# Adding the relative bias inside the score matmuls, from a Hankel tile with its rows reversed

**Profile.** The page is one execution under the profiler, slowest core; times in us unless marked ns, Lnnn a source line. Parts: engine busy times, 40 slices in busy tenths (PEclk is TensorE's granted clock), DMA queues, the critical chain, the costliest instruction groups (busy, mean ns, idle before and its releaser), DMA issues.

```text
span 1392.0 us, 18964 instructions
## 1 busy us (share of the span) xinstructions
PE 1309.6 (94%) x7701; PEld 627.5 (45%) x7701; DVE 377.3 (27%) x840; ACT 249.1 (18%) x406; POOL 61.1 (4%) x102
## 2 busy tenths in 40 slices
PE   6999968969996999999999999999999999999997
PEld 5676447748743334333343334333333333343333
DVE  3001685421325222122221222112222122221223
ACT  2010212220214112111111112111121111111112
POOL 2004220210000000000000000000000000000000
PEclk9999979989998999999999999999999999999999
DMA  9999774596863999999999999999999999999994
GB/s 342 372 352 340 272 268 151 171 366 249 317 286 141 362 428 429 429 429 429 428 428 428 428 428 429 429 429 429 428 428 429 427 429 429 429 429 428 428 428 168
DMA packets 57642, 517.41 MB, mean 372 GB/s; under 512 B 5567, under 2 KB 6807, under 8 KB 32240
## 3 DMA queue, kind: packets, MB, share of 16 engines
q1 hardware_dynamic: 50000, 493.68, 86.2%
q0 software_dynamic: 7280, 22.61, 5.1%
q10 hardware_dynamic: 336, 0.76, 0.2%
HBM read 513.50 MB, written 49.87 MB: 405 GB/s over the span
## 4 chain that ended last, share of the span: by engine, by line
PE 56%; DMA 35%; DVE 6%; issue 1%; ACT 1%; POOL 0%; SPq 0%; DVEq 0%; ACTq 0%
PE psum L572 54%; DMA weights<-in_w_gate_up 34%; PE psum L575 2%; DMA weights<-in_w_mem_kv 1%; DMA weights<-in_cache_mem_kv 1%; DVE qk L1397 1%; DVE weights L1094 1%; DVE samp L1098 0%; DVE weights L1090 0%; DVE samp L1092 0%; DVE pair L1243 0%; DVE x L1425 0%; ACT th L1565 0%; POOL weights L515 0%; DVE kvt L1289 0%
## 5 line engine op out<-in xcount | busy, mean ns | idle before, releaser
L572 PE MATMUL psum<-weights,wsp 128*64 128x512 f32 x2048 | 487.5, 602 | 12.4 <-DMA weights<-in_w_gate_up 10.9
L572 PE MATMUL psum<-weights,merged 128*64 128x512 f32 (+2 forms) x1152 | 272.8, 595 | 1.5 <-issue 1.5
L572 PEld LDWEIGHTS psum<-weights,wsp 128*64 128x64 f32 x2048 | 129.3, 136 | 255.5 <-issue 203.0
L1368 DVE TENSOR_TENSOR hT<-psum,hT 128x264 f32<-128x264 f32 x256 | 98.8, 428 | 514.8 <-PE psum L572 514.8
L572 PE MATMUL psum<-hT,weights 128*128 128x264 f32 x704 | 164.8, 391 | 1.2 <-DVE pair L1243 0.9
L572 PEld LDWEIGHTS psum<-weights,merged 128*64 128x64 f32 (+2 forms) x1152 | 89.7, 140 | 156.3 <-issue 154.6
L572 PEld LDWEIGHTS psum<-hT,weights 128*128 128x128 f32 x704 | 133.5, 192 | 28.8 <-DVE pair L1243 4.5
L1626 ACT COPY bT<-psum 128x264 f32<-128x264 f32 x33 | 12.5, 380 | 476.5 <-PE psum L575 476.5
L572 PE MATMUL psum<-bT,merged 64*128 64x264 f32 x512 | 91.6, 435 | 0.0
L1397 DVE TENSOR_SCALAR qk<-psum,lowest 128x512 f32<-128x512 f32 x64 | 48.0, 751 | 158.3 <-PE psum L572 154.8
L572 PEld LDWEIGHTS psum<-bT,merged 64*128 64x128 f32 x512 | 38.5, 184 | 103.8 <-issue 103.8
(11 more groups left out here) (270 smaller groups left out, 708.5 us busy)
## 6 DMA issues: line engine op xcount, KB each, us to landing
weights<-in_w_gate_up SPq DMA_DIRECT2D x128, 2048.0 KB, 24.6
weights<-in_w_down SPq DMA_DIRECT2D x64, 2048.0 KB, 22.9
out<-in_cache_win_kv SPq DMA_DIRECT2D x8, 4094.0 KB, 22.9
weights<-in_w_in SPq DMA_DIRECT2D x13, 2048.0 KB, 16.4
out<-in_cache_win_kv SPq DMA_DIRECT2D x2, 4088.0 KB, 19.9
weights<-in_cache_mem_kv POOLq DMA_DIRECT2D x14, 512.0 KB, 7.7
weights<-in_cache_win_kv POOLq DMA_DIRECT2D x42, 128.0 KB, 5.2
weights<-in_w_mem_kv SPq DMA_DIRECT2D x2, 2048.0 KB, 17.8
```

The lines of the kernel that those rows point to most:

```text
L572: return nc.tensor.matmul(out, lhsT, rhs, start=start, stop=stop, **kw)
L1368: V.tensor_tensor(acc[:, c, :], p_a[j % 2][part], acc[:, c, :], ALU.add).then_inc(s_acc, 1)
```

**Starting point.**

| what | value |
| --- | --- |
| median of 3 runs | 1393.76 us (1393.2 to 1398.73) |
| the profiled execution: its own time | 1393.76 us |
| its span in the profile | 1392.0 us |
| TensorE busy | 1309.6 us (94%) |
| VectorE busy | 377.3 us (27%) |
| ScalarE busy | 249.1 us (18%) |
| DMA moved | 517.41 MB, mean 372 GB/s |
| chain that ended last | PE 56%, DMA 35%, DVE 6% |

**Reference program.**

```python
steps = np.arange(blk)[:, None] + blk - np.arange(2 * blk)[None, :]
mask = ((steps >= 0) & (steps <= reach))[None] & (key_idx >= 0)
bias = jnp.transpose(bias_table[t5_bucket(np.clip(steps, 0, reach) * dilation)], (2, 0, 1))
logits = jnp.einsum('brnqhc,brnkhc->brnhqk', qb, kb).astype(jnp.float32) / math.sqrt(hd)
logits = jnp.where(mask[:, None], logits + bias.astype(jnp.float32), NEG_INF)
lse = jax.nn.logsumexp(logits, axis=-1)
p = jnp.exp(logits - lse[..., None])
out = jnp.einsum('brnhqk,brnkhc->brnqhc', p.astype(v.dtype), vb)
```

**Patch.** The gather of `hank` reads the rows in DRAM with a stride of one element, so its partitions lie in reversed order, and the 128 copies are not made. A reversed identity `flip` is added to the constants. In each B unit and head TensorE multiplies `flip` by the head's part of `hank` into PSUM, and the product of queries and keys accumulates on it. VectorE's addition goes away; the maximum and the exponential read PSUM. The next scores wait for the exponential in place of the addition, as all units share one PSUM tile for scores.

```diff
--- before.py
+++ after.py
@@ -73,15 +73,16 @@
 
 def shape_constants():
 
-    c = np.zeros((P, 3 * P + 3 + E + NS), np.float32)
+    c = np.zeros((P, 4 * P + 3 + E + NS), np.float32)
     c[:, 0:P] = np.eye(P)
     c[:, P:2 * P] = np.triu(np.ones((P, P)))
     c[:, 2 * P:3 * P] = np.triu(np.ones((P, P)), 1)
-    c[:, 3 * P] = c[:, 3 * P + 1] = 1
-    c[:NS, 3 * P + 2] = 1
-    c[np.arange(P), 3 * P + 3 + np.arange(P) % E] = 1
+    c[:, 3 * P:4 * P] = np.eye(P)[::-1]
+    c[:, 4 * P] = c[:, 4 * P + 1] = 1
+    c[:NS, 4 * P + 2] = 1
+    c[np.arange(P), 4 * P + 3 + np.arange(P) % E] = 1
     for n in range(P // E):
-        c[n * E + E - NS + np.arange(NS), 3 * P + 3 + E + np.arange(NS)] = 1
+        c[n * E + E - NS + np.arange(NS), 4 * P + 3 + E + np.arange(NS)] = 1
     hank = np.zeros((REL_BUCKETS + 1, NG, HANK), np.float32)
     dist = 2 * P - 1 - np.arange(HANK)
     for g, (window, dilation) in enumerate(PAIRS):
@@ -240,12 +241,12 @@
         bT_all = sb("bT", [P, HPG * NT])
         bT = bT_all[:, 0:2 * NT].rearrange("p (j t) -> p j t", j=2)
         lnw = bT_all[:, 0:1024].rearrange("p (a c) -> p a c", a=2)
-        sq = sb("sq", [P, 3 * P + 3 + E + NS])
-        quarters = sq[:, 3 * P + 3:3 * P + 3 + E]
+        sq = sb("sq", [P, 4 * P + 3 + E + NS])
+        quarters = sq[:, 4 * P + 3:4 * P + 3 + E]
         expert_row = quarters[0:PARTS * E, :]
-        sample_sum = sq[:, 3 * P + 3 + E:]
-        ident, triu, before = sq[:, 0:P], sq[:, P:2 * P], sq[:, 2 * P:3 * P]
-        valid = sq[:, 3 * P:3 * P + 3]
+        sample_sum = sq[:, 4 * P + 3 + E:]
+        ident, triu, before, flip, valid = (sq[:, 0:P], sq[:, P:2 * P], sq[:, 2 * P:3 * P], sq[:, 3 * P:4 * P],
+                                            sq[:, 4 * P:4 * P + 3])
         ones = sb("ones", [P, P])
         pick_b = sb("pick_b", [PARTS * E, NS], BF16)
         wspT = sb("wspT", [P, AG, P])
@@ -334,7 +335,6 @@
         spread_b = [w[:, 0:BW] for w in wide]
         spread_c = bank[3]
         rel_rows = nc.dram_tensor("rel_rows", [NG, HPG, HANK], F32)
-        rel_copies = nc.dram_tensor("rel_copies", [NH, P, HANK], F32)
 
 
         s_sq, s_vecr, s_wsp, s_rel, s_sels, s_lnw, s_bsp, s_w00 = (sem("in_" + n) for n in (
@@ -351,13 +351,12 @@
             "ones", "vec", "wspT", "rel_aug", "hrow", "sbias", "xn", "memn", "memT", "xT", "kcT", "kvc", "q", "k", "v", "ktok", "qc",
             "qs", "vts", "sdiag", "selfb", "sk", "va", "vraw", "uT", "aT", "sexp", "sprob", "parmax", "bs", "cs", "th", "merged",
             "masks", "posm", "bexp", "lgs")}
-        s_hcopy = sem("hankel_copied")
         s_hstore, s_hank, s_kv_in, s_kv_used, s_out = sem("hankel_stored"), sem("in_hankel"), sem("kv_in"), sem("kv_used"), sem("out")
         s_kvin = [sem(f"kv_in{n}") for n in range(KEYS)]
         s_qzero, s_qhi, s_qrest, s_qmid, s_qlow, s_qspread, s_qspreadc, s_qread = (
             sem("sample_q_" + n) for n in ("zeroed", "high", "rest", "mid", "low", "spread", "spread_c", "read"))
         s_valin = [sem(f"values_in{n}") for n in range(ROUND)]
-        s_smix, s_biased = sem("sample_mix"), sem("att_biased")
+        s_smix = sem("sample_mix")
         s_kvout, s_kvcout, s_vaout = sem("out_kv"), sem("out_memkv"), sem("out_chunk_v")
         s_copy = sem("out_shift")
         s_score, s_max, s_exp, s_prob, s_turned, s_pt, s_mixed, s_mixout = (sem("att_" + n) for n in (
@@ -501,9 +500,7 @@
             taken(pool, "rel", NG - 1)
             pool.dma_start(rel_rows[:].rearrange("g h x -> h g x"), hrow).then_inc(s_hstore, 16)
             pool.wait_ge(s_hstore, 16)
-            pool.dma_start(rel_copies[:], bass.AP(rel_rows, 0, [[HANK, NH], [0, P], [1, HANK]])).then_inc(s_hcopy, 16)
-            pool.wait_ge(s_hcopy, 16)
-            src = bass.AP(rel_copies, P - 1, [[HANK - 1, P], [P * HANK, NH], [1, 2 * P]])
+            src = bass.AP(rel_rows, 0, [[1, P], [HANK, NH], [1, 2 * P]])
             taken(pool, "xT", KD - 1)
             pool.dma_start(hank, src).then_inc(s_hank, 16)
             nc.gpsimd.memset(q_parts, 0.0).then_inc(s_qzero, 1)
@@ -738,19 +735,19 @@
                     last = wide_tile(o[:, 0:NT], weights(f"g{br_}{m // 4}"), m % 4, hT)
                 elif kind == "score":
                     n, (what, h, t) = a
-                    if n > CH * 2:
-                        pe.wait_ge(s_biased, n - CH * 2)
-                    elif n >= 1:
+                    if n >= 1:
                         pe.wait_ge(s_exp, n)
                     if what == "C":
                         mm(wide[0][:, 0:NM], qcT[:, h, t * P:(t + 1) * P], kcT[:, h, :]).then_inc(s_score, 1)
                     else:
+                        pe.wait_ge(s_hank, 16)
                         nk = (t + 1) * P
                         for g in range(NG):
                             hh = g * HPG + h
                             r = slice(HD * (hh % 2), HD * (hh % 2) + HD)
                             so = wide[0][:, g * 256:g * 256 + nk]
-                            last = mm(so, qT[r, hh // 2, t * P:(t + 1) * P], kT[r, hh // 2, 0:nk])
+                            mm(so, flip, hank[:, hh, 2 * P - nk:2 * P], True, False)
+                            last = mm(so, qT[r, hh // 2, t * P:(t + 1) * P], kT[r, hh // 2, 0:nk], False, True)
                         last.then_inc(s_score, 1)
                 elif kind == "turn":
                     n, (what, h, t) = a
@@ -1209,12 +1206,7 @@
                     else:
                         nk = (t + 1) * P
                         src = wide[0][:, 0:768].rearrange("p (g k) -> p g k", g=NG)[:, :, 0:nk]
-                        scores = probs[n2 % 2].rearrange("p (g k) -> p g k", g=NG)[:, :, 0:nk]
-                        dve.wait_ge(s_hank, 16)
-                        dve.wait_ge(s_turned, n2 - 1)
-                        V.tensor_tensor(scores, src, hank[:, h:NH:HPG, 2 * P - nk:2 * P], ALU.add).then_inc(s_biased, 1)
-                        dve.wait_ge(s_biased, n2 + 1 - CH * 2)
-                        seq(V.tensor_reduce(m, scores, AX.XY, ALU.max))
+                        seq(V.tensor_reduce(m, src, AX.XY, ALU.max))
                         V.tensor_scalar(m, m, -1.0, None, ALU.mult).then_inc(s_max, 1)
 
                     dve.wait_ge(s_exp, n2 + 1)
@@ -1547,8 +1539,9 @@
                                      accum_out=r).then_inc(s_exp, 1)
                     else:
                         nk = (t + 1) * P
-                        scores = probs[n2 % 2].rearrange("p (g k) -> p g k", g=NG)[:, :, 0:nk]
-                        A.activation(scores, scores, ACT.Exp, bias=m, accum_out=r).then_inc(s_exp, 1)
+                        A.activation(probs[n2 % 2].rearrange("p (g k) -> p g k", g=NG)[:, :, 0:nk],
+                                     wide[0][:, 0:768].rearrange("p (g k) -> p g k", g=NG)[:, :, 0:nk], ACT.Exp, bias=m,
+                                     accum_out=r).then_inc(s_exp, 1)
                 elif kind == "turn":
                     n2, (what, h, t) = a
                     w = 2 * P if what == "C" else NG * (t + 1) * P
```

**After the run.** The kernel now needs 1.0% more time.

The changed kernel took 1408.92 us (1407.23 to 1411.33, five runs), beside 1394.33 us for the kernel before on the same chip: a ratio of 1.0101, 95% interval 1.008 to 1.0122. It is slower by 14.6 us. The span in the profile went from 1392.0 to 1408.0 us.

The account below looks back on a forecast made before the run. The prediction took TensorE as the limit where the B units run. 6.8 us for six units plus 2.9 us for the last two, less about 1 us of value wait, gave +8.7 us: 1402.5 us, between 1397 and 1406.

Parts of the forecast that it names:

- TensorE is the limit where the B units run, so VectorE's additions were hidden: B units, 246 to 279 us: TensorE busy 33.00 of 33.00 us, VectorE 16.13, so additions taken off VectorE were mostly hidden.
- The flip products cost what the score products cost: B units: flip products priced like score products, 0.93 us (128 keys) or 1.56 us (256); 10.0 us, 6.8 in six units.
- The last scores wait for the exponential, and the last two units add 2.9 us: Last two B units: the 0.97 us addition goes, scores wait for the exponential (0.93 us) before doubled products; about +2.9 us.
- The earlier key loads are worth nothing: Before the B units: key loads can go out 33 us earlier, but TensorE was busy 75 to 122 us; counted as nothing.
- The wait for the last sample values shrinks by about 1 us: Behind the B units: the 9.98 us wait may shrink by about 1 us as copy traffic issued earlier gets further ahead.
- The experts follow the mixer one for one: Experts after the mixer: they shift by the same time as the mixer, with no term of their own.
- The strongest way to the other side: Value wait mostly contention, drained by the shifted schedule; products overlap better: 3 us of products, less 5 us wait, 1391 us.

**Why the direction was right and the size was wrong.**

The forecast was 1402.5 us, 8.7 us more than before; the kernel took 1408.92 us, 14.6 us more. The main cause: the change puts 24 float32 products of 128 rows on TensorE, 18 of them in a stretch where TensorE had no idle time, and lets them alternate with products of 64 rows. The eight B units' score products take 24.8 us instead of 9.4 us (four units of 2.40 to 2.50 us and four of 3.69 to 3.76 us, for 0.86 and 1.49 us each). With the flip products alone left out the kernel took 1395.40 us beside 1395.37 us for the one before; with them 1408.92 us beside 1394.33 us.

- **TensorE is the limit where the B units run, so VectorE's additions were hidden.** Right. TensorE was busy for 33.00 of 33.00 us from 246 to 279 us before and after. VectorE has 5.6 us less work over the whole span (371.7 us for 377.3), and without the flip products that bought nothing that shows in the time.
- **The flip products cost what the score products cost, 10.0 us for eight units, of which 6.8 us in the first six.** This is the step that failed: the term was 15.4 us. It priced a product by its columns alone, from units in which the three products all had 64 rows, and left out what a change of the row count costs. The products of the first six units took 10.9 us more instead of 6.8. A product behind one of another row count did not find its weights loaded: in the alternating order one takes 0.63 us with 256 columns and 0.42 us with 128, while among its like it took 0.43 and 0.22 us, with 64 rows (inside a unit of the kernel before) as with 128. So each change of the row count cost 0.20 us at either number of columns; without such changes the price of 10.0 us would have been too high, as with 128 rows throughout the eight units' products took 16.3 us, 6.9 us more than before. With 128 rows throughout the kernel took 1401.40 us; with the same six products ordered so that the row count changes twice a unit instead of six times, 1403.05 us; with the alternation kept and the accumulation taken out, 1409.06 us (one run). The Trainium skill, "TensorEngine Tiling (Array Packing)", section "Tiling Modes", states that a change of the tiling mode, unlike a change of the tile, drains TensorE. If products over 64 and over 128 partitions count as two modes, the alternating order has to be slower by that rule, and the traces agree, at 0.20 us a change; that the engine drains, or that this is why, no run here shows.
- **The last scores wait for the exponential, and the last two units add 2.9 us.** That wait was worth less than 0.1 us: in the changed kernel the exponential before the last scores had its sum read out by 297.01 us, and the scores began at 297.07 us, 1.53 us after the value products ahead of them, where the same value products of the next unit took 1.45 us to their successor. The two units added 4.1 us (the scores of the first of them began 10.6 us later than before, at 291.05 us for 280.43, and the value loads that wait for products behind the second went out 14.7 us later). That lies in the products: their scores took 3.69 and 3.76 us instead of 1.49 each, 4.5 us more, less 0.4 us in which TensorE had waited for probabilities before.
- **The earlier key loads are worth nothing.** Right. GpSimd issued the first memory keys at 89.34 us instead of 123.44, and TensorE reached the first B unit at 246.74 us instead of 246.75.
- **The wait for the last sample values shrinks by about 1 us.** It did not: 10.07 us instead of 9.98. In both traces the reload of `x` goes out within 0.02 us of the time at which that wait begins; whether that reload sets its length was not tried. In the traces of the four edited kernels it took between 9.50 and 11.75 us, so that one trace of each kernel does not resolve 1 us.
- **What was not in the sum:** the way from the first value product behind that wait to branch C grew from 6.42 to 7.52 us. The granted clock was at 0.50 (1.2 GHz) over the first 5.4 us of these products (320.74 to 326.1 us) and then at 1.00 (2.4 GHz), where before it was at 0.50 for 3.2 us (305.94 to 309.1 us). The 2.2 us more at half the clock are the 1.1 us. TensorE had stood without a product for 10.24 us ahead of them, and for 10.15 us before. Why the clock rose later is not shown; the alternation alone does not do it, as with the alternation kept and the accumulation taken out the same way took 6.45 us.
- **The experts follow the mixer one for one.** Right: 15.9 us later at the start of branch C, 16.0 us at the end.

The strongest way to the other side was a value wait that drains and products that overlap better than priced, for 1391 us (3 us more and 5 us less make it 1391.8 us). Neither came about: the wait kept its length and the products overlapped worse.

**What to carry to other kernels.**

Work moved onto the engine that is the limit costs its full price, and the work taken off another engine pays only where that engine ended a wait. Price a new matmul from rows in which it has the same neighbours: here 256 columns cost 0.43 us among products of the same row count and 0.63 us where it changed at each product. The mean of a short group (0.50 us for three) has its borders in it, so look at the starts inside the group. If products with 128 and 64 rows have to be mixed, order them so that the row count changes seldom; with two changes a unit instead of six the kernel took 1403.05 us, for the same sums.

**What the runs showed of the hardware.**

A product of 64 rows cost as much as one of 128. Inside a run of three over the same 64 partitions the pitch was 0.43 us for 256 columns (268.79 to 269.65 us before, two products) and 0.22 us for 128; with all 128 partitions it was 0.43 and 0.22 us too. With 256 columns each load inside such a run started 0.2 us ahead, with 64 rows as with 128. Behind a change of the row count the first weight load of a product started only with the product itself, and with a change at each product the pitch was 0.63 and 0.42 us: 0.20 us a change at 256 and at 128 columns.
